# Expert combine: a 0/1 mask and y in two fp32r parts, in place of one fp32 product

### What is the reference?

```python
def chunk(args):                      # per chunk of tokens t, weights cc
    tc, cc = args
    a = jnp.einsum('nd,edf->nef', tc, w_gate)
    u = jnp.einsum('nd,edf->nef', tc, w_up)
    act = jax.nn.silu(a) * u * cc[:, :, None]
    return jnp.einsum('nef,efd->nd', act, w_down)
...
x = x + g2 * _hier_moe(h, w_rg[l], b_rg[l], w_re[l], b_re[l],
                       w_e_gate[l], w_e_up[l], w_e_down[l])
return _rmsnorm(x, g_norm_final)
```

### What was edited?

The routing weight leaves the transposed matrix: the ScalarE, as it copies that matrix out of PSUM, also sums each row (a row has one nonzero at most, so the sum is the slot's weight), and the VectorE makes a 0/1 mask of it. The VectorE then scales y by gain and weight in one operation; the ScalarE rounds y to fp32r (high part), and the VectorE subtracts that for the low part. The combine multiplies the mask with both parts in fp32r, accumulated in the same bank. It uses new buffers for the mask and the two parts, and three more semaphores (their declarations are cut here).

```diff
--- before.py
+++ after.py
@@ -196,6 +196,9 @@
         mL = nc.alloc_sbuf_tensor_at("merged_low", [P, KC, S], F32R, offset=a_off + 2 * 4 * 4096)
 
 
+        m01 = nc.alloc_sbuf_tensor_at("mask_exact", [P, S], F32R, offset=a_off + 4 * 1792)
+        yH = nc.alloc_sbuf_tensor_at("y_high", [P, 1024], F32R, offset=a_off + 4 * 2048)
+        yL = nc.alloc_sbuf_tensor_at("y_low", [P, 1024], F32R, offset=a_off + 4 * 3072)
         ringL = nc.alloc_sbuf_tensor_at("weights_low", [P, 4, HC, P], F32R, offset=slot_off[4])
         ringH = nc.alloc_sbuf_tensor_at("weights_high", [P, 4, HC, P], F32R, offset=slot_off[5])
         quarterL = nc.alloc_sbuf_tensor_at("out_weights_low", [P, 4, QC, UNIT], F32R, offset=slot_off[4])
@@ -216,7 +219,8 @@
         pg = RM[:, 3072:3200].rearrange("p (h s) -> p h s", h=2)
         pw = RM[:, 3200:3456].rearrange("p (h s) -> p h s", h=2)
         hstok = RA[:, 0:1024]
-        pt = RA[:, 1024:1280]
+        ptw = RA[:, 1024:1280]
+        share = st[:, 34:35]
         g2s = pT[:, :, :].rearrange("p a b -> p (a b)")
         cstage = qs[0:TAPS * 8, 0, 0:P]
         gfin = RH[:, 0:2048]
...
@@ -507,8 +511,10 @@
             g.tensor_tensor(pairs, ident[:, 0:GROUPS + EXPERTS], ident[:, 64:64 + GROUPS + EXPERTS], ALU.add)\
                 .then_inc(pairs_ready, 1)
             filled(pool, "A0", "route")
-            g.memset(pt, 0.0).then_inc(pt_ready, 1)
-            g.memset(ysb, 0.0).then_inc(y_ready, 1)
+            pool.sem_inc(pt_ready, 1)
+            g.memset(m01[:, :].bitcast(F32), 0.0).then_inc(m01_ready, 1)
+            g.memset(yH[:, :].bitcast(F32), 0.0).then_inc(yH_ready, 1)
+            g.memset(yL[:, :].bitcast(F32), 0.0).then_inc(y_ready, 1)
             g.memset(actT, 0.0).then_inc(act_ready, 1)
             g.memset(gus, 0.0).then_inc(gus_ready, 1)
 
@@ -741,7 +747,12 @@
             def mask_evac(t):
 
                 act.wait_ge(ptr_done, t + 1)
-                a.activation(pt, bank["A1"][:, 0:S], ACT.Copy).then_inc(pt_ready, 1)
+                a.activation(ptw, bank["A1"][:, 0:S], ACT.Copy, accum_out=share).then_inc(pt_ready, 1)
+
+            def y_high(t):
+
+                act.wait_ge(y_scaled, t + 1)
+                a.activation(yH[:, :], ysb, ACT.Copy).then_inc(yH_ready, 1)
 
             def gather_evac(t):
 
@@ -759,6 +770,7 @@
                 gather_evac(t + 1)
                 if not last:
                     mask_evac(t)
+                y_high(t)
 
             gather_evac(0)
             with act.Fori(0, EXPERTS - 1) as e:
@@ -1122,10 +1134,13 @@
             def combine(banks, r):
 
                 h, q = r // 2, r % 2
-                for g in range(2):
-                    rows = slice(g * TILE, (g + 1) * TILE)
-                    mm(bank[banks[g]], pt[rows, h * P:(h + 1) * P], ysb[rows, q * 512:(q + 1) * 512],
-                       start=True, stop=True).then_inc(cmb_done, 1)
+                for y in (yH, yL):
+                    for g in range(2):
+                        rows = slice(g * TILE, (g + 1) * TILE)
+                        last = mm(bank[banks[g]], m01[rows, h * P:(h + 1) * P], y[rows, q * 512:(q + 1) * 512],
+                                  start=(y is yH), stop=(y is yL))
+                        if y is yL:
+                            last.then_inc(cmb_done, 1)
 
             def down(t, n):
 
@@ -1155,6 +1170,7 @@
                     if n == 1:
 
                         pe.wait_ge(pt_ready, t + 1)
+                        pe.wait_ge(m01_ready, t + 1)
                         pe.wait_ge(y_ready, t + 1)
                         combine(ROUNDS[0], 0)
                         combine(ROUNDS[1], 1)
@@ -1203,6 +1219,7 @@
                 with pe.If(o < n_over):
                     tile(o + EXPERTS, more=o + 1 < n_over)
             pe.wait_ge(pt_ready, n_over + EXPERTS + 1)
+            pe.wait_ge(m01_ready, n_over + EXPERTS + 1)
             pe.wait_ge(y_ready, n_over + EXPERTS + 1)
             for r in range(4):
                 if r == 2:
@@ -1695,9 +1712,15 @@
                     .then_inc(act_ready, 1)
                 if not final:
                     turned_evac(t + 1)
+                dve.wait_ge(pt_ready, t + 2)
+                v.tensor_scalar(m01[:, :], ptw, 0.0, None, ALU.is_gt).then_inc(m01_ready, 1)
                 dve.wait_ge(slot_free["w5"], before("w5", "expert", t) + 2)
 
-                v.tensor_tensor(ysb, pairT[:, :], g2s, ALU.mult).then_inc(y_ready, 1)
+                v.scalar_tensor_tensor(out=ysb, in0=pairT[:, :], scalar=share, in1=g2s,
+                                       op0=ALU.mult, op1=ALU.mult).then_inc(y_scaled, 1)
+                dve.wait_ge(y_scaled, t + 1)
+                dve.wait_ge(yH_ready, t + 2)
+                v.tensor_tensor(yL[:, :], ysb, yH[:, :].bitcast(F32), ALU.subtract).then_inc(y_ready, 1)
                 if final:
                     turned_evac(t + 1)
```

More of the change, by code:

```diff
@@ L264, in block_kernel @@
             gexp_in pexp_in plan_ready pg_ready pw_ready gather_done hstok_ready turned_done hsel_ready ptr_done pt_ready pv_done
-            gus_ready gut_done sil_ready act_ready y_ready cmb_done add_done fin_ssq fin_ms fin_root
+            gus_ready gut_done sil_ready act_ready m01_ready y_scaled yH_ready y_ready cmb_done add_done fin_ssq fin_ms fin_root
             fin_ready stored""".split()
@@ L271, in block_kernel @@
          gexp_in, pexp_in, plan_ready, pg_ready, pw_ready, gather_done, hstok_ready, turned_done, hsel_ready, ptr_done, pt_ready, pv_done,
-         gus_ready, gut_done, sil_ready, act_ready, y_ready, cmb_done, add_done, fin_ssq, fin_ms, fin_root,
+         gus_ready, gut_done, sil_ready, act_ready, m01_ready, y_scaled, yH_ready, y_ready, cmb_done, add_done, fin_ssq, fin_ms, fin_root,
          fin_ready, stored) = (sem(n) for n in names)
```

### What does the profiler show before the change?

The page is one execution under the profiler, slowest core; times in us unless marked ns, Lnnn a source line. Parts: engine busy times, 40 slices in busy tenths (PEclk is TensorE's granted clock), DMA queues, the critical chain, the costliest instruction groups (busy, mean ns, idle before and its releaser), DMA issues.

```text
span 1931.7 us, 26481 instructions
## 1 busy us (share of the span) xinstructions
PE 1815.8 (94%) x9929; PEld 1066.0 (55%) x9929; DVE 720.3 (37%) x1389; ACT 374.6 (19%) x548; POOL 250.7 (13%) x127
## 2 busy tenths in 40 slices
PE   4599899998999999898899999999999999999994
PEld 0178788886999999798333333333333333333331
DVE  0021776666344335444442232322323223222233
ACT  1001111112333331343111112111121111211111
POOL 1000000001555554664000000000000000000000
PEclk8689999999999999899899999999999999999997
DMA  9945778875667757998699999999999999999981
GB/s 399 409 144 173 224 255 266 263 242 194 214 207 243 245 175 244 304 306 310 275 401 425 421 418 419 413 416 421 416 422 414 419 418 417 416 415 418 418 360 44
DMA packets 231537, 627.95 MB, mean 325 GB/s; under 512 B 10684, under 2 KB 186836, under 8 KB 187604
## 3 DMA queue, kind: packets, MB, share of 16 engines
q1 hardware_dynamic: 229552, 621.97, 84.5%
q10 hardware_dynamic: 1956, 5.60, 0.8%
HBM read 622.82 MB, written 2.10 MB: 324 GB/s over the span
## 4 chain that ended last, share of the span: by engine, by line
PE 87%; DMA 6%; DVE 5%; issue 1%; ACT 0%; DVEq 0%; SPq 0%; ACTq 0%
PE bank_A L1152 23%; PE bank_T L1138 12%; PE bank_A L799 11%; PE bank_L L1104 6%; PE bank_L L985 6%; DMA weight_slots<-in_w_ada 6%; PE bank_OM L1127 4%; PE bank_A L1001 3%; PE bank_A L1000 3%; PE bank_A L1002 3%; PE bank_T L1127 3%; DVE ada_acc L1254 2%; PE bank_L L1113 2%; PE bank_A L1166 1%; PE bank_OM L1031 1%
## 5 line engine op out<-in xcount | busy, mean ns | idle before, releaser
L1152 PE MATMUL bank_A<-weight_slots,region_m 128*64 128x512 f32 x2048 | 452.0, 594 | 1.5 <-DVE region_m L1676 1.5
L1152 PEld LDWEIGHTS bank_A<-weight_slots,region_m 128*64 128x64 f32 x2048 | 144.2, 137 | 299.4 <-issue 299.4
L799 PE MATMUL bank_A<-region_a,weight_slots 128*128 128x256 f32 (+1 forms) x1344 | 287.2, 375 | 2.3 <-DVE region_a L1282 2.2
L799 PEld LDWEIGHTS bank_A<-region_a,weight_slots 128*128 128x128 f32 x1344 | 252.0, 194 | 34.8 <-issue 6.5
L1138 PE MATMUL bank_T<-weight_slots,region_m 128*64 128x512 f32 x1024 | 232.3, 595 | 1.5 <-DVE region_m L1694 1.5
L1671 DVE TENSOR_TENSOR x_resid<-x_resid,bank_OM 128x512 f32<-128x512 f32 x130 | 83.5, 684 | 390.4 <-PE bank_OM L1127 390.4
L1254 DVE SCALAR_TENSOR_TENSOR ada_acc<-weight_slots,c_T,ada_acc 128x256 f32<-128x256 f32 x360 | 188.7, 524 | 12.9
L486 POOL TENSOR_TENSOR weights_low<-weight_slots,weights_high 128x1024 fp32r<-128x1024 f32 x64 | 157.7, 2475 | 198.8 <-ACT weights_high L640 197.1
L1000 PE MATMUL bank_A<-h_high,weights_high 128*128 128x256 f32 x512 | 147.8, 289 | 0.0
L1002 PE MATMUL bank_A<-h_high,weights_low 128*128 128x256 f32 x512 | 144.8, 283 | 0.0
L1001 PE MATMUL bank_A<-h_low,weights_high 128*128 128x256 f32 x512 | 144.8, 283 | 0.0
(11 more groups left out here) (298 smaller groups left out, 1821.1 us busy)
## 6 DMA issues: line engine op xcount, KB each, us to landing
weight_slots<-in_w_e_gate SPq DMA_DIRECT2D x128, 1024.0 KB, 9.3
weight_slots<-in_w_e_up SPq DMA_DIRECT2D x128, 1024.0 KB, 11.4
weight_slots<-in_w_e_down SPq DMA_DIRECT2D x64, 2048.0 KB, 9.0
weight_slots<-in_w_ada SPq DMA_DIRECT2D x48, 2048.0 KB, 9.5
weight_slots<-in_w_in SPq DMA_DIRECT2D x38, 2048.0 KB, 13.5
weight_slots<-in_w_o SPq DMA_DIRECT2D x8, 2048.0 KB, 10.6
weight_slots<-in_w_a_up SPq DMA_DIRECT2D x16, 512.0 KB, 3.9
weight_slots<-in_w_b_out SPq DMA_DIRECT2D x8, 1024.0 KB, 8.0
```

What stands on the lines that cost most here:

```text
L799: last = mm(bank[name][:, t0:S], w[:, k, j * P:(j + 1) * P], hT[:, k, t0:], start=(k == 0), stop=(k == KC - 1))
L1152: last = mm(A0[g * TILE:(g + 1) * TILE, :], hsel[:, ks % HC, ks // HC, :], w[:, g, k, :], start=(ks == 0), stop=(ks == KC - 1), skip_group ...
```

### How fast was the old version?

| What | Value |
| --- | --- |
| median of 3 runs | 1933.21 us (1931.4 to 1933.89) |
| the profiled execution's own time | 1933.46 us |
| its span in the trace | 1931.7 us |
| PE busy | 1815.8 us (94%), 9929 instructions |
| PEld (weight loads) busy | 1066.0 us (55%) |
| DVE / ACT / POOL busy | 720.3 (37%) / 374.6 (19%) / 250.7 us (13%) |
| chain that ended last, by engine | PE 87%, DMA 6%, DVE 5%, issue 1% |
| line 1127 (combine) in that chain | bank_OM 4%, bank_T 3% |
| issue to landing, expert weights | gate 9.3, up 11.4, down 9.0 us |
| HBM read | 622.82 MB |

### What happened to the run time?

The edit saved 1.2% of the run time.

| | before | after |
| --- | --- | --- |
| median | 1932.31 us (4 runs, 1931.4 to 1933.89) | 1909.19 us (4 runs, 1907.28 to 1912.08) |
| ratio, 95% interval | | 0.988 [0.9865, 0.9895] |
| the profiled execution's own time | 1933.46 us | 1912.08 us |
| its span | 1931.7 us | 1910.3 us |

The change takes 23.1 us, 1.2%. The profiled execution of after is 2.9 us above its median; its expert stage began 3.5 us later than that of before (first gate/up product at 938.02 against 934.53 us), in work that the change does not touch (3.3 us of it is there by the last product of an early stage, L799 before and L811 after, at 467.7 and 471.0 us), so tile times are compared here and not absolute positions. The lines of the kernel moved down, by 12 to 19 in the parts shown of TensorE and VectorE: the combine is L1140, the gate/up products L1167, the down products L1153.

What follows compares the result with a forecast made beforehand. TensorE, never idle, bounds the 30.15 us tile until DMA binds near 29.5 us. 14 tiles x 1.6 plus 18 x 0.65 is 34 us, plus about 1 us for the last combine: 1898 us, between 1877 and 1916.

Steps and rivals of the forecast that it cites:

- side by side fp32r pairs: Combine stretch: eight fp32r products as four overlapping pairs, 0.96 us plus some 0.2 us start-up, saving about 0.8 us.
- new work on ScalarE and VectorE: Between y leaving PSUM and the combine: off the path, y's low part ready near 1511.2, combine starting at 1514.45.
- DMA takes gain back: Expert-stage weight loads: at 426 GB/s a 12.58 MB tile can't go below about 29.5 us for long.
- the last combine: End of the expert stage: the final combine gives about 1 us on top of the tiles' 34 us.
- The capped tile: Later expert tiles, waiting for weights: about 29.5 us each, 18 tiles saving 0.65 us each.
- head start of the loads: Expert stage: weights some 14 us ahead of use, spent at 1.0 us a tile in about 14 tiles.
- The way it could have ended slower: Combine: row halves not overlapping for fp32r, eight products taking 2.24 us against 1.92, 1954 us; chance of slower 0.04.

### Why was the prediction right, and where it was too hopeful?

**The main cause, outright.** The combine's products run in two stretches a tile. Two fp32r products (fp32r is the rounded four-byte type of the diff) in place of each fp32 product take a stretch from 1.92 to 1.12 us and TensorE's tile from 30.15 to 28.56 us. That holds for the first dozen tiles. Then the weights, 12.58 MB a tile at 424 GB/s, set 29.67 us. The kernel came down by 23.1 us, from 1932.3 to 1909.2 us. With a quarter of the gate and up loads left out, the changed kernel took 1887.6 us and the kernel before 1932.6 us: the change saves TensorE 45.0 us, and the DMA rate takes about half of that back. With the low part's product left out, TensorE had still less to do and the kernel took the same 1909.2 us.

**Right: the side by side fp32r pairs.** The forecast took eight fp32r products as four pairs of 0.24 us with 0.2 us of start-up, 0.8 us saved a stretch. The trace has pairs 0.23 us apart and 0.80 us saved. With only the fp32 product put back and all other new work kept, the kernel took 1933.5 us and its stretch 1.92 us. The Trainium skill, "TensorEngine Tiling (Array Packing)", section "Tiling Modes", lists two row tiles of 64 rows by 128 columns as one of the array's modes; this trace agrees, with both halves of each pair inside 0.23 us.

**Right: the new work on ScalarE and VectorE is off the path in steady tiles.** The forecast had the low part of y ready about 3 us ahead of the combine that reads it. The trace has 3.0 us (1524.51 against 1527.55 us), and the kernel with that work but the old product has the old tile, 30.15 us.

**Right in kind: DMA takes gain back.** The kernel before showed a DMA share of 1.01 though TensorE never waited; the forecast set a floor under the tile from its undisturbed stretches, 426 GB/s, and expected TensorE to run into it. It did: with the low part's product left out, TensorE's early tiles fell further, to 27.75 us, and the later ones stayed at 29.7 us. The Trainium skill, "DMA: Bandwidth & Descriptors", section "Measured (HBM→SBUF, 128 partitions, SWDGE, issued from GpSimd)", has 425 GB/s for a 16 MB load by one core alone; the late tiles here, loaded from SyncE, agree with 424. "HBM Reference" of the Trainium skill, "Specifications (TRN2)", gives about 358 GB/s as a core's effective share, and adds that a core streaming alone measures about 425; here, on one core, the second figure is the one that holds.

**Too hopeful: the size of what remains.** The forecast was 14 tiles at 1.6 us and 18 at 0.65 us, 34 us, with 1 us for the last combine, 1898 us; the measured time is 11 us above. The intervals between a once-a-tile instruction, ScalarE's copy of the gate/up result, show in the two traces where the gain lies: 0.8 us from the start of the expert stage to the first copy; eleven intervals of 28.56 us in place of 30.15, 11 x 1.585 = 17.4 us; one of 29.41 us, 0.7 us; seventeen of 29.67 us, 17 x 0.48 = 8.2 us; 0.5 us behind the last copy; less 2.2 us in the second interval, 32.32 us, and 0.6 us in the last, 30.75 us. That is 24.8 us; the profiled execution of after entered the stage 3.5 us late, by a scatter in earlier, unchanged work, and the two spans differ by 21.4 us. By the forecast's own terms: the tiles at TensorE's pace gave 18.2 us (0.8 and 17.4) where it had 22.4; those at the pace of the loads 8.9 us (0.7 and 8.2) where it had 11.7; what lies behind the last copy 0.5 us where it had 1; and the two long intervals cost 2.8 us where it had nothing. Two terms were mis-sized. The capped tile was taken at 29.5 us and is 29.67 us, because the best stretches of 6 us (426 GB/s) are not what a whole tile sustains (424); over eighteen later tiles that is 3 us. And the time at TensorE's own pace ended sooner, after eleven short intervals, where fourteen tiles were forecast. The forecast had a head start of the loads of 14 us, spent at 1.0 us a tile. Each tile used 1.1 us of it (29.67 less 28.56), and the time from issue to landing of a gate load grew from 10.5 us near 980 us to 22.6 us near 1330 us, then stood at 22.7 to 23.0 us: the head start was about 12 us.

**Missed: a stall in one early tile.** The forecast put VectorE's new work off the path everywhere. In one tile, the second, VectorE also computes the plan for overflowing experts, some 30 small operations behind the scaling of y. The new operations push these back: the first add to the residual starts 8.3 us behind the tile's first combine product (981.87 against 973.60 us), where before it started 5.8 us behind (977.46 against 971.70). So TensorE waits for VectorE's adds before the second half of that tile's combine:

```profile
980.90 0.54 DVE L1530 TENSOR_SCALAR region_m<-iota,rank_cols,stats 128x64 f32<-128x64 f32 x2 [0.33 <-DVE weight_cols L1679]
981.36 0.60 DVE L1702 TENSOR_SCALAR region_m<-iota,rank_cols,weight_cols 128x128 f32<-128x128 f32 x2
981.87 1.28 DVE L1688 TENSOR_TENSOR x_resid<-x_resid,bank_OM 128x512 f32<-128x512 f32 x2
983.07 1.28 DVE L1688 TENSOR_TENSOR x_resid<-x_resid,bank_T 128x512 f32<-128x512 f32 x2
```

```profile
983.21 0.50 PE L1140 MATMUL bank_OM<-y_high,mask_exact 64*128 64x512 f32 x2 [1.39 <-DVE x_resid L1688]
983.54 0.40 PE L1140 MATMUL bank_OM<-y_low,mask_exact 64*128 64x512 f32 x2
984.40 0.76 PE L1140 MATMUL bank_T<-y_high,mask_exact 64*128 64x512 f32 x2 [0.46 <-DVE x_resid L1688]
```

(The two fences are the timeline of after on VectorE and on TensorE.) TensorE starts its second stretch 9.6 us after the first (973.60), where later tiles need 8.1 us. The interval takes 3.8 us more than its neighbours, 32.32 against 28.56 us; with a quarter of the gate and up loads left out it is still 32.29 us, so the stall is not made by DMA, and with the fp32 product put back, where TensorE comes to its second stretch later, it is 31.13 against 30.15 us. Of the 3.8 us TensorE is idle for 1.85; most of the rest is products at a lower granted clock, as the last section shows.

The plan also tells the DMA queue which experts to load, and the queue waited for it longer (in order: before, the first add on VectorE and the queue's wait; after, the queue's wait):

```profile
977.46 1.28 DVE L1671 TENSOR_TENSOR x_resid<-x_resid,bank_OM 128x512 f32<-128x512 f32 x2
SPq L427 <- DVE plan_i L1657: 6.1, 1, 6.1
SPq L431 <- DVE plan_i L1674: 8.6, 1, 8.6
```

It issued the third expert's first load 38.96 us behind the stage's first gate/up product (976.98 less 938.02) in place of 38.06 us (972.59 less 934.53). Just before that load DMA is all but idle, and from it on the loads run without a gap (windows of after, columns as in the table of the last section):

```profile
975.00:977.50 2.50, 2.50 (x14) 0.86 (x12) 2.26 (x9) 0.00 (x0) 0.00 (x0) 1.00 0.06 26
977.00:1867.00 890.00, 869.92 (x4296) 319.86 (x4292) 314.55 (x531) 182.89 (x241) 0.00 (x0) 1.00 1.01 424
```

The 30 experts that were left to load, at 29.67 us each, are these 890 us. So the end of the loads is set by when this run starts and by its rate: the plan delays it by 0.9 us, and TensorE's stall, through which the loads kept running at 425 to 427 GB/s, does not. How much of either reaches the kernel's time was not tried. With the low part's product left out, the run of loads started 0.8 us sooner in the stage (38.12 us), yet from the first gate/up product to the end of the span it took 972.4 us against 972.3 us, so the 0.9 us may not reach it in full.

**The way it could have ended slower.** Had the two row halves not run side by side, the forecast had 1954 us; the pairs 0.23 us apart exclude that.

### What carries over to other kernels?

Where one engine is busy all the time, ask at once what the next limit is and how far off: here TensorE's tile could give 1.59 us, but the weights' tile lay only 0.48 us below the old one, and everything past that came only from the head start of the loads. A DMA share near 1 does not tell whether DMA binds (it did not at 419 GB/s and 1.01); here the time from issue to landing did, as it grew tile by tile, from 10.5 to 22.6 us, until it took up the whole lead. And work that is off the path in a steady tile must be checked against the one tile that carries extra work on the same engine.

### What did the runs show of the hardware that was not expected?

A wait of TensorE for VectorE early in the expert stage costs more than its idle time: the granted clock falls behind it. Busy time by window in after (us, then busy time and instructions of PE, PEld, DVE, ACT, POOL, then the granted clock, the DMA share, GB/s):

```profile
980.00:983.20 3.20, 1.81 (x10) 0.36 (x6) 2.84 (x9) 1.32 (x2) 0.00 (x0) 1.00 1.01 425
983.20:988.00 4.80, 4.33 (x16) 2.02 (x18) 4.05 (x7) 0.94 (x2) 0.00 (x0) 0.64 1.01 427
988.00:992.00 4.00, 4.00 (x22) 1.29 (x20) 0.00 (x0) 1.03 (x1) 0.00 (x0) 1.00 1.01 426
```

TensorE was idle for 1.39 us and again for 0.46 us, and from the end of the first wait its mean granted clock over 4.8 us was 0.64, a mix of its two levels, 1.2 and 2.4 GHz; four transposes (L1182) took 1.12 us there against 0.66 us in other tiles. With the fp32 product put back, where the same wait was 0.6 us, the clock stayed at 1.00. So it did in the late tiles of after, with one wait for weights of 0.88 us each, and in the later tiles with the high part's product alone, with two such waits, 0.33 and 1.31 us.

In the last tile it fell again, to 0.59 between 1868 and 1871 us: TensorE waited 1.31 us for weights and then 1.85 us for VectorE, and the first half of the down products took 5.35 us in place of 3.65:

```profile
1860.63 3.65 PE L1167 MATMUL bank_A<-weight_slots,region_m 128*64 128x512 f32 x16 [1.31 <-DMA weight_slots<-in_w_e_up]
1867.84 5.35 PE L1153 MATMUL bank_T<-weight_slots,region_m 128*64 128x512 f32 x16 [1.85 <-DVE region_m L1711]
```

With the high part's product alone, a kernel that also waits for weights, that half took 5.35 us again, behind a wait of 1.98 us. With a quarter of the gate and up loads left out it took 3.65 us behind the same 1.85 us, with no wait for weights ahead of it. That a second wait shortly before makes the difference is an inference from these three runs; how long the waits must be, and how close, they do not show.
